# A hybrid attention layer on 8 cores: another order for the opening, early transposes in other PSUM banks

### Which function is being tuned?

```python
def prompt_layer(h, p, lw):            # h: 2 x 16384 x 1024
    qa, ka, va, za, qb, kb, vb, zb, ga, gb = project(h, g_in, w_in, ...)   # rms_norm(h) @ w_in, q and k normed per head
    oa = band_attention(qa, chunk_band(ka, 2), chunk_band(va, 2), alibi, valid, sink_win)    # 64-row chunks, 2 back
    ob = band_attention(qb, chunk_band(kb, 8), chunk_band(vb, 8), rel_pos, valid, None)      # 8 chunks back
    branch_a = (oa * silu(za)) @ w_o_win
    branch_b = (ob * silu(zb)) @ w_o_band
    h = h + (sigmoid(ga) * branch_a + sigmoid(gb) * branch_b) @ w_out
    gate = sigmoid(rms_norm(h, g_ple) @ w_ple_gate)
    return h + gate * (p @ w_ple)
# sample_layer: the same for 8 x 64 rows, whose keys and values are a cache of 1024 rows and their own
```

### What was edited?

- `early_banks` takes the three banks of scores and values for the opening's transposes: of x (tiles 0 to 6), of k and a (tiles 0 to 5), and of some q. `psum` is the list of all eight banks. Before the first scores and the first values, `early_free` waits until those banks are let go.
- Piece v is loaded in two halves (`v_load`), the second with a semaphore of its own (`ld_v2`); each half of the contraction waits for its half.
- GpSimd's loads: the order is v's first half behind two tiles of x, and pieces k, a, qb and the tiles of x ahead of the first reciprocal root; the tables (`tab`) come behind qa.
- TensorE's opening has another order: v of tiles 0 to 4, then k of 0 to 4; qb and qa of tiles 4, 5 and 6 ahead of the first scores; za, zb and the gate pieces of tiles 4 and 5 between the scores of 4 and 5. ScalarE, VectorE and GpSimd follow; the exponentials of the tables are cut up and put between other work.
- In tile 6's scores, v of tile 7 and g0 of tile 6 come earlier.
- In the last tiles ScalarE has e(t, 2), e(t, 4) and e(t, 6) one place earlier; VectorE masks (em) earlier and takes gow behind the sample tile's masks.

```diff
--- before.py
+++ after.py
@@ -266,6 +270,20 @@
                     pe.wait_ge(s_, n_)
                 return ps_mm[i]
 
+            def take_early(key, *let_go):
+                i, before = early_banks.take(key, let_go)
+                bank_of[key] = 5 + i
+                for s_, n_ in before:
+                    pe.wait_ge(s_, n_)
+                early_banks.ended(key)
+                return psum[5 + i]
+
+            def early_free(*which):
+
+                for i in which:
+                    for s_, n_ in early_banks.let_go[i]:
+                        pe.wait_ge(s_, n_)
+
             def take_lazily(key, *let_go):
 
                 i, before = banks.take(key, let_go)
@@ -289,13 +307,15 @@
                 ri = PIDX[nm]
                 w = PIECES[ri][2] - PIECES[ri][1]
                 if lo == 0:
-                    if t <= 5:
+                    if t <= 6:
                         pe.wait_ge(ld_win[ri], 16)
                     if t == 6 and not early:
                         pe.wait_ge(d_m2, 1)
                     elif t <= 7:
                         pe.wait_ge(d_xT, t + 1)
                     bank_free = take_lazily((nm, t), *freed(nm, t))
+                elif nm == "v" and t < 3:
+                    pe.wait_ge(ld_v2, 16)
                 bank = ps_mm[bank_of[nm, t]]
                 xa = xT_of(t, early)
                 for c in range(lo, hi):
@@ -304,44 +324,51 @@
                     if c == 0:
                         for s_, n_ in bank_free:
                             i._wait_ge(s_, n_)
+                    if c == 3 and nm == "v" and t < 7 and hi == 8:
+                        pe.wait_ge(ld_v2, 16)
                 if hi == 8:
                     i.then_inc(mm["z" if nm[0] == "z" else "g" if nm[0] == "g" else nm], 1)
                     banks.ended((nm, t))
 
             def x_tr(t):
 
-                bank = take(("xt", t), (d_xT, t + 1)).bitcast(BF16)
+                bank = (take_early if t < 7 else take)(("xt", t), (d_xT, t + 1)).bitcast(BF16)
                 pe.wait_ge(ld_ident, 16)
                 pe.wait_ge(d_xc, t + 1)
                 src = xcast_of(t)
                 for c in range(8):
                     i = pe.transpose(bank[:, c * 128:(c + 1) * 128], src[:, c * 128:(c + 1) * 128], ident[:])
                 i.then_inc(m_xt, 1)
-                banks.ended(("xt", t))
+                if t >= 7:
+                    banks.ended(("xt", t))
 
             def k_tr(t):
-                bank = take(("tk", t), (a_kb, nkv(t))).bitcast(BF16)
+                bank = (take_early if t < 6 else take)(("tk", t), (a_kb, nkv(t))).bitcast(BF16)
                 pe.wait_ge(d_kn, nkv(t))
                 for c in range(4):
                     i = pe.transpose(bank[:, c * 128:(c + 1) * 128], qkn[:, 1152 + c * 128:1280 + c * 128], ident[:])
                 i.then_inc(m_tk, 1)
-                banks.ended(("tk", t))
+                if t >= 6:
+                    banks.ended(("tk", t))
 
             def a_tr(t):
-                bank = take(("ta", t), (a_ka, na(t))).bitcast(BF16)
+                bank = (take_early if t < 6 else take)(("ta", t), (a_ka, na(t))).bitcast(BF16)
                 pe.wait_ge(d_an, na(t))
                 pe.transpose(bank[:, 0:128], qkn[:, 1024:1152], ident[:]).then_inc(m_ta, 1)
-                banks.ended(("ta", t))
+                if t >= 6:
+                    banks.ended(("ta", t))
 
             def q_tr(t, nm):
                 off, s_, dn, done = (0, a_qa, d_qan, m_tqa) if nm == "qa" else (512, a_qb, d_qbn, m_tqb)
                 n_ = nq(t) if t <= 7 else 5
-                bank = take(("t" + nm, t), (s_, n_)).bitcast(BF16)
+                early = t == 4 or (t == 5 and nm == "qb")
+                bank = (take_early if early else take)(("t" + nm, t), (s_, n_)).bitcast(BF16)
                 pe.wait_ge(dn, nq(t))
                 for c in range(4):
                     i = pe.transpose(bank[:, c * 128:(c + 1) * 128], qkn[:, off + c * 128:off + (c + 1) * 128], ident[:])
                 i.then_inc(done, 1)
-                banks.ended(("t" + nm, t))
+                if not early:
+                    banks.ended(("t" + nm, t))
 
             def z_tr(n_, key, src, hf, *ready):
 
@@ -494,92 +521,110 @@
 
 
             x_tr(0); x_tr(1)
-            inproj(0, "v"); inproj(1, "v")
-            x_tr(2); x_tr(3)
-            inproj(2, "v"); inproj(3, "v")
-            x_tr(4); x_tr(5)
-            inproj(4, "v"); inproj(5, "v")
-            inproj(0, "k"); inproj(1, "k"); inproj(2, "k")
+            inproj(0, "v", 0, 4); inproj(1, "v", 0, 4)
+            x_tr(2)
+            inproj(2, "v", 0, 4)
+            inproj(0, "v", 4, 8); inproj(1, "v", 4, 8); inproj(2, "v", 4, 8)
+            x_tr(3)
+            inproj(3, "v", 0, 4)
+            x_tr(4)
+            inproj(3, "v", 4, 8)
+            inproj(4, "v")
+            inproj(0, "k"); inproj(1, "k")
+            x_tr(5)
+            inproj(2, "k"); inproj(3, "k")
+            inproj(4, "k", 0, 4)
             k_tr(0)
-            inproj(3, "k")
+            inproj(4, "k", 4, 8)
+            inproj(5, "v", 0, 4)
             k_tr(1)
+            inproj(5, "v", 4, 8)
+            k_tr(2)
+            inproj(5, "k")
+            k_tr(3)
             inproj(3, "a")
-            inproj(4, "k")
-            k_tr(2)
-            inproj(4, "a")
-            inproj(5, "k")
-            k_tr(3); a_tr(3)
-            inproj(5, "a")
+            x_tr(6)
+            inproj(4, "a"); inproj(5, "a")
             k_tr(4)
-            inproj(4, "qb")
-            a_tr(4)
-            inproj(5, "qb")
-            k_tr(5); a_tr(5)
+            inproj(4, "qb", 0, 4)
+            a_tr(3)
+            inproj(4, "qb", 4, 8)
+            k_tr(5); a_tr(4)
+            inproj(5, "qb", 0, 4)
+            a_tr(5)
+            inproj(5, "qb", 4, 8)
+            inproj(6, "qb", early=True)
+            inproj(4, "qa", 0, 4)
             q_tr(4, "qb")
-            inproj(4, "qa")
+            inproj(4, "qa", 4, 8)
+            inproj(5, "qa")
             q_tr(5, "qb")
-            x_tr(6)
-            inproj(5, "qa")
+            inproj(6, "qa", early=True)
+            inproj(4, "za", 0, 4)
             q_tr(4, "qa")
-            q_k_there(4, 0); scores(4, 0)
-            inproj(4, "za", 0, 4)
-            q_tr(5, "qa")
+            inproj(4, "za", 4, 8)
+            q_k_there(4, 0); early_free(0, 1); scores(4, 0)
+            inproj(5, "za", 0, 4)
             q_k_there(4, 1); scores(4, 1)
-            inproj(4, "za", 4, 8)
-            pv(4, "A", 0, [0])
+            inproj(5, "za", 4, 8)
+            early_free(2); pv(4, "A", 0, [0])
             q_k_there(4, 2); scores(4, 2)
-            inproj(5, "za", 0, 4)
+            inproj(4, "zb", 0, 4)
             pv(4, "A", 0, [1])
             scores(4, 3)
-            inproj(5, "za", 4, 8)
+            inproj(4, "zb", 4, 8)
             pv(4, "A", 1, [0, 1])
             scores(4, 4)
-            inproj(6, "qa", 0, 4, early=True)
+            q_tr(5, "qa")
+            inproj(5, "zb", 0, 4)
             pv(4, "B", 0, [2, 3])
             scores(4, 5)
-            inproj(6, "qa", 4, 8, early=True)
+            inproj(5, "zb", 4, 8)
             pv(4, "B", 0, [4])
             q_k_there(4, 6); scores(4, 6)
-            inproj(6, "a", early=True)
+            inproj(4, "g0", 0, 4)
...
@@ -1029,78 +1078,91 @@
                     act.wait_ge(s_, v_)
                 act.copy(actT[:, 0:512], ps_mm[bank_of[key]].bitcast(BF16)[:, 0:512])._wait_ge(m_tz, ntz).then_inc(a_at, 1)
 
...
+                                   scale=-(2.0 ** -(h + 1))).then_inc(a_tab, 1)
+
+            def tables_b(hf):
+                act.activation(out=tabB[:, hf * 1024:(hf + 1) * 1024], in_=stageB[:, hf * 1024:(hf + 1) * 1024],
+                               func=AF.Exp)._wait_ge(d_tab, hf + 1).then_inc(a_tab, 1)
 
 
             act.activation(out=esink, in_=esink, func=AF.Exp)._wait_ge(ld_cons, 16).then_inc(a_sink, 1)
-            xs(0); xs(1); xs(2); xs(3)
-            v_out(0); v_out(1)
-            xs(4)
-            v_out(2); v_out(3)
+            xs(0); xs(1); xs(2)
+            v_out(0); v_out(1); v_out(2)
+            xs(3); xs(4)
+            v_out(3); v_out(4)
+            sq(0, "k"); sq(1, "k"); sq(2, "k")
             xs(5)
-            v_out(4); v_out(5)
-            sq(0, "k"); sq(1, "k"); sq(2, "k")
+            sq(3, "k")
             kb_out(0)
-            sq(3, "k")
+            sq(4, "k")
             kb_out(1)
+            v_out(5)
+            kb_out(2)
+            sq(5, "k")
+            kb_out(3)
             sq(3, "a"); va_out(3)
-            sq(4, "k")
-            kb_out(2)
             sq(4, "a"); va_out(4)
-            sq(5, "k")
-            kb_out(3); ka_out(3)
+            xs(6)
+            kb_out(4)
             sq(5, "a"); va_out(5)
-            tables()
+            ka_out(3); kb_out(5)
+            ka_out(4)
...
@@ -1178,17 +1242,17 @@
             xs(SM)
             e(t, 1)
```

(247 more changed lines are left out.)

85 lines of the change are left out of this document (38 added, 47 removed).

### Where does the old version spend its time?

The page is one execution under the profiler, slowest core; times in us unless marked ns, Lnnn a source line. Parts: engine busy times, 40 slices in busy tenths (PEclk is TensorE's granted clock), DMA queues, the critical chain, the costliest instruction groups (busy, mean ns, idle before and its releaser), DMA issues.

```text
span 1267.2 us, 24062 instructions; the slowest of 8 cores (1253.4 to 1267.2 us)
## 1 busy us (share of the span) xinstructions
PE 1178.8 (93%) x8216; PEld 569.0 (45%) x8216; DVE 726.5 (57%) x1491; ACT 639.6 (50%) x983; POOL 470.4 (37%) x517
## 2 busy tenths in 40 slices
PE   4777888999999999999999999999999999998677
PEld 2333444444444444444444444444444444443333
DVE  3444454555666566666556556665666666665444
ACT  3454344555555555555555555555555555554332
POOL 3533122334443344444333344433444443334420
PEclk9888999999999999999999999999999999999978
DMA  9999104333333333333333333333333333432730
GB/s 194 202 168 163 18 3 102 82 76 75 69 77 67 77 83 83 79 75 79 78 83 83 75 76 69 77 66 77 83 83 79 75 79 94 99 92 64 113 95 26
DMA packets 177750, 108.82 MB, mean 86 GB/s; under 512 B 155808, under 2 KB 161056, under 8 KB 175424
## 3 DMA queue, kind: packets, MB, share of 16 engines
q1 hardware_dynamic: 159520, 73.17, 23.6%
q0 software_dynamic: 18112, 34.12, 16.9%
HBM read 80.83 MB, written 21.50 MB: 81 GB/s over the span
## 4 chain that ended last, share of the span: by engine, by line
PE 84%; DVE 4%; issue 4%; POOL 3%; DMA 2%; ACT 2%; SPq 1%; DVEq 0%; ACTq 0%; POOLq 0%
PE psmm L302 46%; PE psmm L440 25%; PE pso L419 4%; PE pss L387 4%; PE psmm L457 2%; POOL st L1735 2%; PE pss L378 1%; DMA W_in<-w_in 1%; DVE st L1258 1%; DMA y<-xb 1%; ACT ET L992 1%; ACT scr L935 1%; PE psmm L851 1%; DVE qkn L1289 0%; PE psmm L698 0%
## 5 line engine op out<-in xcount | busy, mean ns | idle before, releaser
L302 PE MATMUL psmm<-W_in,xT 128*128 128x512 bf16 (+1 forms) x2776 | 648.7, 375 | 8.2 <-DVE qkn L1289 6.3
L302 PEld LDWEIGHTS psmm<-W_in,xT 128*128 128x128 bf16 x2776 | 246.1, 99 | 259.5 <-issue 24.4
L992 ACT ACTIVATE ET<-pss 128x1024 bf16<-128x1024 f32 x213 | 217.3, 1020 | 145.3 <-PE pss L387 122.1
L1735 POOL TENSOR_TENSOR st<-st,mhalf 128x8 f32<-128x8 f32 (+1 forms) x137 | 193.4, 1416 | 46.8 <-DVE st L1262 43.7
L1006 ACT ACTIVATE tg<-psmm,st 128x512 bf16<-128x512 f32 x128 | 87.9, 687 | 192.7 <-PE psmm L302 192.7
L1746 POOL TENSOR_TENSOR zs<-ont,zs 128x256 bf16<-128x256 f32 x126 | 84.0, 667 | 199.8 <-DVE ont L1357 199.8
L1331 DVE TENSOR_TENSOR ET<-ET,tabAs 128x1024 bf16<-128x1024 bf16 x64 | 44.0, 688 | 129.6 <-ACT ET L992 129.6
L440 PE MATMUL psmm<-W_pg,actT 128*128 128x512 bf16 x512 | 117.4, 383 | 0.0
L440 PE MATMUL psmm<-W_out,actT 128*128 128x512 bf16 x512 | 116.4, 380 | 0.5 <-DVE actT L1436 0.4
L935 ACT ACTIVATE scr<-psmm 128x512 f32<-128x512 f32 (+1 forms) x137 | 70.8, 518 | 73.0 <-PE psmm L302 65.8
L1419 DVE SCALAR_TENSOR_TENSOR psmm<-t1t,psmm 128x512 f32<-128x512 f32 x64 | 41.7, 693 | 103.6 <-PE psmm L457 103.6
(11 more groups left out here) (185 smaller groups left out, 1343.4 us busy)
## 6 DMA issues: line engine op xcount, KB each, us to landing
y<-xb SPq DMA_DIRECT2D x32, 512.0 KB, 2.9
xb<-xm SPq DMA_DIRECT2D x29, 512.0 KB, 3.7
W_in<-w_in POOLq DMA_DIRECT2D x10, 1024.0 KB, 29.8
xT<-xmT POOLq DMA_DIRECT2D x28, 256.0 KB, 3.9
W_out<-xh POOLq DMA_DIRECT2D x4, 512.0 KB, 10.9
pT<-pmT POOLq DMA_DIRECT2D x32, 64.0 KB, 2.4
W_out<-w_out POOLq DMA_DIRECT2D x2, 1024.0 KB, 13.0
W_pg<-w_pg POOLq DMA_DIRECT2D x2, 1024.0 KB, 12.2
```

Source lines behind the costliest of these rows:

```text
L302: i = pe.matmul(bank[:, 0:w], xa[:, c * 128:(c + 1) * 128], W_in[ri][:, c, :], start=(c == 0), stop=(c == 7))
L992: act.activation(out=E[:], in_=ps_s[:], func=AF.Exp)._wait_ge(m_sc, g).then_inc(a_e, 1)
L1735: pool.tensor_tensor(out=st[:, o + 26 + c:o + 26 + c + nh], in0=st[:, o + c:o + c + nh], in1=mhalf[:, 0:nh], op=ALU.pow)._wait_ge(rdy, n_( ...
```

### What were the times without the change?

| | us |
|---|---|
| median of 3 runs | 1267.62 |
| the runs | 1264.73 to 1295.23 |
| the profiled execution | 1268.78 |
| its span, slowest core (2) | 1267.2 |
| the spans of the 8 cores | 1253.4 to 1267.2 |
| PE busy in it | 1178.8 (93%) |
| DVE / ACT / POOL busy | 726.5 / 639.6 / 470.4 |

### Did it help?

Change in run time: -3.1%.

The kernel takes 1226.95 us instead of 1267.63 (medians): 40.7 us less, a ratio of 0.9692, 95% interval 0.9665 to 0.9719. The ratio is of means, without one far slower run of each kernel (1295.23 us before, 1410.62 after). The profiled execution took 1226.43 us; its slowest core, 6, has a span of 1224.9.

The account below looks back on a forecast made before the run. TensorE was taken to bound nearly all of the kernel except its opening, where it lacked work. Start 4, order 10, clock minus 2 and tail 2 summed to 14 us gained: 1254 us, 1243 to 1266 in 8 cases of 10.

Parts of the forecast that it names:

- The order gets back 40 to 50% of the idle time: Opening, 17.6 to 104.6 us: independent products between norms and transposes recover 40 to 50% of 22.7 us TensorE idle: 10 us.
- The clock takes 2 us back: Opening: granted clock was 0.80 from 60 to 104.6 us; a denser opening may lose some gain there: minus 2 us.
- The halved first weight gives 4 us: Start: half of piece v arrives in half the 7.7 us, so products begin near 13.7 us, not 17.57: 4 us gained.
- The tail gives 2 us: From 1200 to 1234 us, TensorE idle 13 us, 7.7 for the sample keys' norm, almost unchanged; earlier masks may save 2.
- The loop passes it on whole: Loop between opening and tail: untouched by the change, it passes the gain on whole.
- The way to slower: Opening: early scores of tiles 4 and 5 wait for cut-up tables and gate work, losing 14 us and about 6 more: 1274.

### Why was the prediction wrong?

The forecast was 1254 us, a gain of 14; the kernel took 1226.95, a gain of 40.7.

The main cause: in the opening TensorE waited for banks, norms and transposes that waited for each other, and paid twice, in idle time and in a lowered clock behind it. The new order puts independent products into those waits and the transposes into three other PSUM banks. TensorE reaches the first transpose of tile 7's x after 102.1 instead of 132.5 us (median core): 30 of the 40.7 us, 22 of them idle time and about 8 the clock's. Most of the rest, about 10 us, is the new order of the last tiles. On core 2, between 17.6 and 104.6 us, TensorE ran 591 instructions instead of 385, at a granted clock of 1.00 and 1.00 instead of 0.92 and 0.80. Parts of the opening by runs: the three banks alone, in the old order, gave 11.4 us; taking only tile 6's early queries out of the new kernel cost 7.4 us; filling the old kernel's waits with useless products, which only keeps the clock up, gave 5.5 us. These overlap (banks with filler gave no more than banks), so they aren't summed. What the rest of the new order gave, ahead of the first scores and between those of tiles 4 and 5, was not measured by itself.

Point by point:

- The order gets back 40 to 50% of the idle time, 10 us: this is the step that failed. Two faults. I counted idle time only up to 104.6 us, while the reordered work goes on to 135.8. And I read a product's wait of 3.39 us on VectorE as a wait for a norm, when a product can only wait for the bank that the norm reads; with three more banks, in the old order, such waits were gone. On core 2 TensorE was busy 92.7 us of the 136 up to the first transpose of tile 7's x, and is now busy 82.4 of the 102.5: idle time fell from 43 to 20 us, and 10 us of busy time went with the clock.
- The clock takes 2 us back: wrong in sign. I took 0.80 as something a denser stretch could make worse. It was low because TensorE had waited: it was busy 3.1 of the 6 us before the clock first fell, to 0.57. With 56 useless products in the waits the clock stayed at 1.00 and the kernel got 5.5 us faster.
- The halved first weight gives 4 us: the first product did start 3.2 us sooner (13.6 against 16.8), but nothing of it can be told from noise at the end. With piece v (the first weight) loaded whole the kernel took 1227.37 us. The lead was kept up to the first transpose of tile 7's x, and half of it was lost behind that, at a wait for the output weight W_out, which seven of eight cores have with halves and none has with v whole.
- The tail gives 2 us: mis-sized. With the last tiles' orders put back the kernel took 1236.76 us, so they are worth 9.8, or 9.0 on the median core. I gave 7.7 of the 13 us idle between 1200 and 1234 us to the largest wait, which the change leaves. But that wait began at 1196.2, and only 3.9 us of it lie in that stretch; the other 9 were waits of 3.14 and 1.69 us for masks, and of 1.21 and 2.85 at the sample tile. They fell to 0.76, 0.60, nothing and 1.38. Nor was the largest wait for the norm of the sample's keys, which was done at 1192.1: it was for the PSUM bank of the sample's a piece, held until GpSimd had got from issuing loads to a reciprocal root. The three turns of the loop that also keep values got 0.7 us shorter each, because the mask goes ahead of that copy.
- The loop passes it on whole: right. A turn takes 34.1 us before and after, and the 28.2 us that the new kernel is ahead at the first product with pT (the p rows) of tile 4 are 28.1 at that of tile 7.
- Not in the forecast: the slowest core sets the time. Before, the cores reached the first transpose of tile 7's x between 128.9 and 135.8 us, after between 101.0 and 102.8. Over all runs the slowest core ended 5.2 us above the median core before and 3.6 after, so this is about 2 us of the gain; the 8.9 and 2.6 us of the two profiled executions overstate it.
- The way to slower, that early scores wait for tables and gates, did not come about: the first scores came 13.9 us sooner.

### What carries over to other kernels?

Where one engine sets the time but its start is sparse, count its idle time up to the point where old and new have done the same work, and price the low clock behind it as well: both come back together when independent work fills the waits. Ask of each wait whether it is for data or for room, and lend the opening the PSUM banks that a later stage will need. Time won at the very start is only worth something up to the next wait for a load; look for that wait before you book it. And when a wait ends with an engine that only reads a bank, follow it on: the largest wait of the tail led from TensorE over VectorE to GpSimd, whose list has issues of loads ahead of a reciprocal root.

### What did the runs show of the hardware?

- 56 more products made a kernel 5.5 us faster, by the granted clock: 1.00 instead of 0.80 between 60 and 105 us (core 2), and 1.90 instead of 3.59 us for the same eight products.
- The clock falls with no long wait. In the old opening the longest wait behind the first weight was 3.39 us; on core 2 the clock was granted at 0.57 between 50 and 54 us, before that wait began; the waits ahead of this fall were of 0.88 and 2.05 us. Cores 0 and 2, which run the same program, had 0.96 and 0.83 between 60 and 120 us, and were 6.6 us apart at the first transpose of tile 7's x.
- A wait for a load can cost more than its length: on core 6 W_out's took 2.18 us (3 us behind another of 1.48), and the eight products behind it 1.7 us more than at full clock. On cores 1 and 3, where that wait was 0.9 and 1.1 us, the sixteen products behind it took 3.61 us, as at full clock.
